# Norm statistics taken two columns behind, and a last projection whose first two columns are split

### Which function is being tuned?

```python
def rms_norm(x, g):
    xf = x.astype(jnp.float32)
    y = xf * lax.rsqrt(jnp.mean(xf * xf, axis=-1, keepdims=True) + EPS)
    return (y * g.astype(jnp.float32)).astype(x.dtype)

def adaln(cond, w_mod, b_mod):
    m = (jax.nn.silu(cond) @ w_mod + b_mod)[:, None, :]
    return jnp.split(m, N_MOD, axis=-1)

def channel_mlp(h, w1, w2):
    a = jax.nn.relu(h @ w1)
    return (a * a) @ w2

def trunk(x, cond, ret_states, layers, final_norm, rows):
    ...
        sh1, sc1, g1, sh2, sc2, g2 = adaln(cond, p["w_mod"], p["b_mod"])
        hmod = rms_norm(x, p["norm1"]) * (1.0 + sc1) + sh1
        ...
        x = x + g1 * mix
        hmod = rms_norm(x, p["norm2"]) * (1.0 + sc2) + sh2
        x = x + g2 * channel_mlp(hmod, p["ffn_w1"], p["ffn_w2"])
    return rms_norm(x, final_norm), new_states
```

### Which lines change?

In the stages out0, w2 of layer 0 and out1, the statistics of column mg-2 are taken behind column mg, instead of those of column mg-1; those of column 6 then go between the first two columns of the next projection. The last projection does likewise. In the gate stage the scale vector (0, 4) comes behind gate columns 1 and 3 and the gate vector (0, 2) behind 4 and 5, in place of the gate vector behind 1 and 3 and the scale vector behind 5 and 7; the order of loads follows. In the last projection, columns 0 and 1 of group 0 run over k tiles 0 to 27 one after the other and then over 28 to 31, and the claims of all six banks ahead of it are dropped for one claim a column.

```diff
--- before.py
+++ after.py
@@ -55,7 +55,7 @@
 
 
 IN0 = {"q": 0, "k": 1, "v0": 2, "v1": 3, "g0": 4, "g1": 5, "u": 6, "z": 7}
-MODS_GATE = {1: (0, 2, 0), 3: (0, 2, 1), 5: (0, 4, 0), 7: (0, 4, 1)}
+MODS_GATE = {1: (0, 4, 0), 3: (0, 4, 1), 4: (0, 2, 0), 5: (0, 2, 1)}
 MODS_OUT0 = {1: (0, 3, 0), 3: (0, 3, 1)}
 MODS_W1 = ({1: (0, 5, 0), 2: (0, 5, 1), 4: (1, 1, 0), 6: (1, 1, 1)}, {2: (1, 5, 0), 4: (1, 5, 1)})
 MODS_W2 = {1: (1, 0, 0), 2: (1, 0, 1), 4: (1, 2, 0), 6: (1, 2, 1)}
@@ -91,7 +91,7 @@
             if l == 0 and m in MODS_W2:
                 s.append(("mod",) + MODS_W2[m])
     free = s[0:4] + [("in0", 0, IN0[p]) for p in ("q", "u", "k", "v0", "v1", "z")]
-    free += [s[12], ("in0", 0, IN0["g0"]), s[13], s[14], ("in0", 0, IN0["g1"]), s[15]] + s[16:]
+    free += [s[12], ("in0", 0, IN0["g0"])] + s[13:16] + [("in0", 0, IN0["g1"])] + s[16:]
     return s, free
 
 
@@ -659,8 +659,9 @@
 
             pe.wait_ge(*ve.at("sh", n))
             pe.wait_ge(*ac.at("h", n, 6, 0))
-            for key, w, m in zip(keys, ws, ms):
-                from_h(key, w, m, list(range(7)), True, False)
+            from_h(keys[0], ws[0], ms[0], list(range(7)), True, False)
+            stats(n, 6)
+            from_h(keys[1], ws[1], ms[1], list(range(7)), True, False)
             stats(n, 7)
             pe.wait_ge(*ac.at("h", n, 7, 0))
             for key, w, m in zip(keys, ws, ms):
@@ -690,8 +691,8 @@
             freed(key, lambda gi: ve.at("x", 1, mg, gi))
             if mg % 2 == 1:
                 mm.mark("piece", pk)
-            if mg > 0:
-                stats(1, mg - 1)
+            if mg > 1:
+                stats(1, mg - 2)
             mod_behind(MODS_OUT0, mg)
 
         def mlp_up(l, n):
@@ -727,8 +728,8 @@
                 chunk(key, 0, w, 0, aA, 512, list(range(32)), True, True)
             freed(key, lambda gi: ve.at("x", 2, mg, gi))
             mm.mark("piece", key)
-            if mg > 0:
-                stats(2, mg - 1)
+            if mg > 1:
+                stats(2, mg - 2)
             mod_behind(MODS_W2, mg)
 
 
@@ -792,8 +793,8 @@
             freed(key, lambda gi: ve.at("x", 3, mg, gi))
             if mg % 4 == 3:
                 mm.mark("piece", pk)
-            if mg > 0:
-                stats(3, mg - 1)
+            if mg > 1:
+                stats(3, mg - 2)
 
         mlp_up(1, 3)
 
@@ -806,27 +807,36 @@
             pe.wait_ge(*ac.at("nsq", 4, k, gi))
             pe.matmul(PS[b][:, 0:b_ - a], ones_bf[:, :], nsq[:, k % 2, a:b_], start=(k == 0), stop=(k == 7)).then_inc(*mm.up("ss", 4, k, gi))
 
-        for b in range(6):
-            claim(b)
-        for gi in range(2):
-            for mg in range(8):
-                pk = ("w2", 1, mg)
-                b = (8 * gi + mg) % 6
+        def last_part(gi, mg, ks):
+            pk = ("w2", 1, mg)
+            b = (8 * gi + mg) % 6
+            if ks[0] == 0:
                 claim(b)
                 if gi == 0:
                     pe.wait_ge(*piece_ready(pk))
-                w = piece(pk)
-                a, b_, c = GRPS[gi]
-                for k in range(32):
-                    if gi == 0 and mg == 0 and k in (0, 28, 30):
-                        pe.wait_ge(*ac.at("a", 1, {0: 27, 28: 29, 30: 31}[k]))
-                    inst = pe.matmul(PS[b][:, 0:b_ - a], w[:, k, :], aT[:, k, a:b_], start=(k == 0), stop=(k == 31))
+            w = piece(pk)
+            a, b_, c = GRPS[gi]
+            for k in ks:
+                inst = pe.matmul(PS[b][:, 0:b_ - a], w[:, k, :], aT[:, k, a:b_], start=(k == 0), stop=(k == 31))
+            if ks[-1] == 31:
                 inst.then_inc(*mm.up("w2", 1, mg, gi))
                 readers[b] = [ve.at("x", 4, mg, gi)]
-                if mg > 0:
-                    last_stats(gi, mg - 1)
+
+        pe.wait_ge(*ac.at("a", 1, 27))
+        last_part(0, 0, list(range(28)))
+        last_part(0, 1, list(range(28)))
+        pe.wait_ge(*ac.at("a", 1, 31))
+        last_part(0, 0, list(range(28, 32)))
+        last_part(0, 1, list(range(28, 32)))
+        for gi in range(2):
+            for mg in range(8):
+                if gi == 1 or mg >= 2:
+                    last_part(gi, mg, list(range(32)))
+                if mg >= 2:
+                    last_stats(gi, mg - 2)
                 elif gi == 1:
-                    last_stats(0, 7)
+                    last_stats(0, 6 + mg)
+        last_stats(1, 6)
         last_stats(1, 7)
```

### What did one profiled run look like?

How to read it: one execution, slowest core, us unless ns; L and a number is a source line. 1 busy time by engine, 2 the same in 40 slices (tenths; PEclk the granted TensorE clock), 3 DMA queues, 4 the chain that set the end, 5 groups by cost and what they waited for, 6 DMA issues and landing times.

```text
span 737.6 us, 12575 instructions; the slowest of 8 cores (733.7 to 737.6 us)
## 1 busy us (share of the span) xinstructions
PE 646.2 (88%) x4502; PEld 388.7 (53%) x4576; DVE 283.9 (38%) x656; ACT 294.7 (40%) x509; POOL 45.4 (6%) x87
## 2 busy tenths in 40 slices
PE   3119878999589899999999999999899999899995
PEld 0115634456256465666666655666555656544484
DVE  0632444244567224444321212766533444301123
ACT  4543644236422247777611213111157777601021
POOL 0100000000111000100000000000000000000000
PEclk9999989999789999999999999999999999999999
DMA  7899996123557999899869989399764498510013
GB/s 205 134 166 206 220 197 112 17 69 93 108 101 114 164 167 172 146 174 155 137 120 162 152 144 156 73 167 167 120 120 86 88 170 139 109 41 0 1 44 128
DMA packets 18508, 93.06 MB, mean 126 GB/s; under 512 B 2448, under 2 KB 5904, under 8 KB 8720
## 3 DMA queue, kind: packets, MB, share of 16 engines
q0 software_dynamic: 11088, 78.78, 63.5%
q1 hardware_dynamic: 7360, 13.48, 5.8%
HBM read 165.78 MB, written 5.24 MB: 232 GB/s over the span
## 4 chain that ended last, share of the span: by engine, by line
PE 81%; DMA 6%; DVE 4%; ACT 3%; issue 3%; SPq 1%; POOL 0%; DVEq 0%; ACTq 0%; POOLq 0%
PE ps L635 49%; PE ps L343 15%; PE ps L823 11%; DMA ring<-l_w_in 3%; DMA ring<-l_w_mod 2%; PE ps L408 2%; DMA xT<-xin 2%; DVE xo L1169 1%; PE ps L358 1%; ACT hoN L933 1%; SPq L270 1%; DVE bst L1242 0%; PE ps L357 0%; DVE xT L1382 0%; PE ps L746 0%
## 5 line engine op out<-in xcount | busy, mean ns | idle before, releaser
L635 PE MATMUL ps<-hT,ring 128*128 128x258 bf16 (+1 forms) x1375 | 231.6, 325 | 2.0 <-DVE wbias L1328 0.3
L635 PEld LDWEIGHTS ps<-hT,ring 128*128 128x128 bf16 x1408 | 136.7, 98 | 88.1 <-issue 0.9
L1330 DVE TENSOR_TENSOR tq<-ps,rstd 128x256 f32<-128x256 f32 (+1 forms) x160 | 88.5, 557 | 94.1 <-ACT aT L1063 51.9
L1060 ACT ACTIVATE rl<-tq,wbias 128x256 f32<-128x256 f32 (+1 forms) x128 | 76.3, 605 | 32.1 <-DVE tq L1330 29.4
L823 PE MATMUL ps<-aT,ring 128*128 128x512 bf16 (+1 forms) x508 | 85.0, 326 | 2.2 <-ACT rl L1060 1.9
L635 PE MATMUL ps<-aT,ring 128*128 128x256 bf16 (+1 forms) x504 | 83.9, 325 | 0.4
L1310 DVE SCALAR_TENSOR_TENSOR xT<-ps,mod,xT 128x256 f32<-128x256 f32 (+1 forms) x48 | 29.1, 617 | 113.8 <-PE ps L635 113.8
L1048 ACT ACTIVATE hT<-xT,Amod 128x256 bf16<-128x256 f32 (+1 forms) x48 | 26.8, 605 | 111.2 <-DVE xT L1310 98.6
L823 PEld LDWEIGHTS ps<-aT,ring 128*128 128x128 bf16 x512 | 50.0, 98 | 35.6 <-issue 2.4
L635 PEld LDWEIGHTS ps<-aT,ring 128*128 128x128 bf16 x512 | 49.8, 98 | 32.0
L1063 ACT ACTIVATE aT<-rl 128x768 bf16<-128x768 f32 x64 | 54.0, 843 | 6.1 <-ACT rl L1060 0.4
(11 more groups left out here) (122 smaller groups left out, 551.7 us busy)
## 6 DMA issues: line engine op xcount, KB each, us to landing
ring<-l_ffn_w POOLq DMA_DIRECT2D x32, 1024.0 KB, 12.1
ring<-l_w_mod POOLq DMA_DIRECT2D x24, 1024.0 KB, 11.6
ring<-l_w_in POOLq DMA_DIRECT2D x14, 1024.0 KB, 18.5
xT<-xin SPq DMA_DIRECT2D x8, 384.0 KB, 8.8
xo<-xoth SPq DMA_DIRECT2D x3, 1024.0 KB, 14.9
ring<-l_w_out POOLq DMA_DIRECT2D x4, 768.0 KB, 14.7
ns<-Sfp SPq DMA_DIRECT2D x8, 256.0 KB, 2.2
ring<-l_w_out POOLq DMA_DIRECT2D x2, 1024.0 KB, 13.4
```

Of the source, the lines that this page charges most:

```text
L635: inst = pe.matmul(PS[b][:, 0:width], w[:, k, m * 128:(m + 1) * 128], rhs(k), start=(first and k == ks[0]), stop=(last and k == ks[-1]))
L1060: act.activation(rl[:, m % 2, a:b_], tq[m % 3][:, a:b_], AF.Relu, bias=wbias[2 * l][:, m, c:c + 1]).then_inc(*ac.up("relu", l, m, gi))
L1330: dve.tensor_tensor(out[:, a:b_], PS[b][:, 0:b_ - a], rstd[:, a:b_], OP.mult).then_inc(*ve.up(*sig, gi))
```

### What were the times without the change?

| | us |
|---|---|
| time, median of 3 runs (lowest to highest) | 737.94 (736.76 to 738.19) |
| the profiled execution's own time | 738.69 |
| its span, slowest core (all cores) | 737.6 (733.7 to 737.6) |
| TensorE matmul busy | 646.2 (88%) |
| VectorE busy | 283.9 (38%) |
| ScalarE busy | 294.7 (40%) |
| TensorE's share of the chain that ended last | 81% |

### What happened to the run time?

New time over old: 0.986, so faster.

| | before | after |
|---|---|---|
| time, median | 738.01 us | 727.64 us |
| ratio of the times | | 0.986 (95% interval 0.984 to 0.9879) |
| the profiled execution's own time | 738.69 us | 727.46 us |
| its span, slowest core (all cores) | 737.6 (733.7 to 737.6) | 726.4 (720.7 to 726.4) |
| TensorE matmul busy | 646.2 us | 642.2 us |

The kernel is faster by 10.4 us, 1.4%. One of the four runs of the kernel after took 791.28 us, with the four cores of one die at a lower clock; the median counts it, the ratio is of the other three (726.86 to 727.82 us). The two pages count 4502 matmuls each, and TensorE was busy for 4 us less: some of them went faster.

The account below looks back on a forecast made before the run. TensorE was taken to bound the kernel where the change acts, so its removed waits shorten the span. Terms 5.7 + 3.4 + 0.7 + 0.6 = 10.4 us off 737.9; predicted 727.8 us, range 725.3 to 731.5.

Parts of the forecast that it names:

- two waits: Statistics matmuls of column 0 in both output projections: 6.0 us of TensorE waiting for squares, 0.3 us left, 5.7 us gained.
- the clock behind them: After each output projection's wait TensorE's clock falls to about half; without the idle no drop, 3.4 us gained.
- the order of two vectors in the gate stage: Scale ahead of gate vector: the first projection's second half no longer waits 1.0 us for the modulation's bank; gain 0.7 us.
- waits on banks that are long free: Ahead of the last projection: dropping the waits on all six banks may give 0.6 us of the 1.0 us before the first matmul.
- the split of its first two columns: Last projection, split at k tile 28: hides nothing by itself, the last square ending at 643.6 us, before matmul 28 is reached.
- The other side: First projection and MLP weights, asked for in another order and sooner, make TensorE wait: 740 us; slower by over 0.2%, chance 0.03.
- the columns of the second projections: Statistics in the second projections: columns of 7 us, which never waited.

### Why was the prediction right?

The prediction was 727.8 us, and 727.64 us was measured. Four terms were added up: two waits (5.7 us), the clock behind them (3.4 us), the order of two vectors in the gate stage (0.7 us), and waits on banks that are long free (0.6 us). All four were there. In what follows, a term's measured size is the time between two fixed points of the program, the median of the eight cores.

**The main cause.** In each of the two output projections out0 and out1 the matmul on the first column's squares came right behind the paired first two columns, and TensorE stood idle for 3.0 us while VectorE and ScalarE made those squares. With the statistics two columns behind, a whole column stands in between. These waits and the clock that fell behind them make up 9.8 us of the gain. The view of waits gave them as 6.0 us, of which the prediction expected 0.3 us to remain; in the trace of the changed kernel both are gone and a wait of 0.3 us for a bank is new. With only the statistics moved, the kernel took 727.23 us against 737.5 us, the full gain of the whole change within what is measured. With only the statistics moved back in the changed kernel, it took 736.01 us.

**The clock.** The prediction said that the stretches at half clock behind the waits, 1.7 us of loss each, follow from the idle time and would go with it. This was an inference from their place alone. With both waits kept and filled with 26 matmuls whose sums are thrown away, the granted clock stayed at 1.00, 2.4 GHz, on all cores, where it had fallen to 0.50, and the kernel took 733.85 us, 3.65 us less than before. Between the fixed points the filling brought 1.50 us in out0 and 1.69 us in out1, 3.2 us against 3.4 us forecast. The Trainium skill (TensorE: Matmul & The Clock Gate, Part 1) describes the clock as gated to 1.2 GHz unless TensorE is busy; the trace agrees, 0.50 of full clock after the idle and 1.00 with the idle filled.

**A term that was too small.** The waits were sized at 5.7 us. What parts the kernel with the waits filled from the one with only the statistics moved is their own price, 3.16 us in out0 and 3.45 us in out1, 6.6 us in all. The larger part of the difference is in out1. Its columns are 2.93 us of matmuls, and the squares of a column were ready about 3 us after its matmuls; with the statistics one column behind, every second statistics matmul waited 0.24 us, three times in all (0.7 us), and the columns stood on average 3.05 us apart instead of 2.93. The prediction's step read the view of waits as the whole of the waiting, and such slivers are not in it; the starts of successive columns in the chain show them. The rest is in the long waits themselves: the view counts from the end of a matmul's record, 0.38 us after its start, while the next could have started after 0.22 us, so each is 0.16 us longer than the view says.

**A term that was too large.** The scale ahead of the gate vector was to bring 0.7 us. Of two kernels that differ here only in this order, both with the statistics moved, the way from gate column 3 to the first modulation of out0 took 21.59 us in the old order and 21.19 us in the new one, 0.4 us less. The 1.0 us wait for the bank behind the modulation is gone, but the first projection now waits 0.4 us at its start for the gate of column 7, where the modulation matmuls used to stand in between.

**The last projection.** The prediction held that the split of its first two columns would hide nothing, the last square being ready over 5 us ahead of its use, and that dropping the six waits on banks would bring 0.6 us. The stretch ahead of it became 0.63 us shorter, and 0.53 us with the six waits alone dropped. Only the first of the six was for a bank that was still in use; the other waits came one after another behind VectorE's last reading of that bank, 0.106 us each. The 0.10 us that the split kernel has more is one further wait that no longer stands there. The split itself brought nothing there.

**The other side.** The weights asked for in another order might have been caught up with. TensorE never did: the waits after gate column 3 name no DMA in the trace after, and from out0 to out1 it took 257.54 us, the old time and one pair of statistics matmuls that has moved there.

**A reading that was wrong and did no harm.** The prediction gave the columns of the second projections 7 us. That is right for the last projection; those of layer 0 take over 10 us, for the modulations behind two successive ones start 11.5 us apart. Either is far longer than the 3 us that the squares take.

The terms as measured, 6.6 + 3.2 + 0.4 + 0.6 = 10.8 us, are the sum of 10.4 us forecast to within 0.4 us, with errors that partly cancel. That the forecast time came out to 0.2 us is in part luck: the kernel before alone scatters by 1.4 us between runs. The traces give gate stage and last projection 1.0 us together; the times don't show it, since with the statistics alone the kernel was as fast as with everything (ratios 0.9865 and 0.986). The slowest core starts the gate stage some us sooner or later from run to run, and that can hide as much.

### What carries over to other kernels?

Where one engine reduces what two others make from its last result, put the reduction at least one whole unit of its own work behind, and compare the length of that unit with the length of the others' chain: where they are about equal it loses a little at each step, and the view of waits doesn't show it. Price an idle time of TensorE with the granted clock of the next few us as well: here 3.0 us of idle cost 1.5 to 1.7 us more through the clock. Waits on what has long been free are not free when they stand behind the one that matters (0.106 us each here): put the wait that is met last at the end.

### What did the runs show of the hardware?

- The same idle of 3.0 us does not always make the clock fall. In the kernel before it did on all eight cores in out0 and in out1. In the changed kernel with the statistics moved back it did on two of eight in out0 and on all eight in out1. In the kernel with only the six waits on banks dropped, all eight fell in out0; in out1 seven cores took 70.8 to 71.1 us and one took 69.36 us, and its granted clock from 520 to 540 us was 1.00 in spite of a wait of 2.98 us. What decides it is open. A shorter idle time of 0.8 to 1.05 us some 7 us ahead goes with the fall in out0, but the fall in out1 came without one on 23 of 24 cores.
- The fall is not tied to the wait's end. On the slowest core before, the wait in out0 ended at 247.6 us and the granted clock was 0.50 from 249.5 to 253.0 us, when TensorE had been busy again for 1.9 us. Over both waits and the eight cores it began between 0.3 us ahead of the wait's end and 2.0 us behind it. Where the clock is low and nothing at that place explains it, look for an idle time ahead of it. The Trainium skill (TensorE: Matmul & The Clock Gate, Part 1) says that the point of change is not tied to the kernel's start and varies from run to run; cores of one execution that differ at the same wait agree with that.
- Matmuls put into two waits of 3.0 us, whose sums are thrown away, made the kernel 3.65 us faster.
- A wait of TensorE's sequencer for what is long met took 0.106 us: eight, three and two waits behind the one that mattered gave 1.04, 0.51 and 0.40 us to the first matmul.
